# An mLSTM block rewritten: token-major values and gate, gate rows scanned during the projection, both directions on one state

## The diff under test

Values and output gate of the mLSTM are projected token-major (tokens on partitions, 512 outputs wide), in eight passes of 30 products in place of eight tiles of 48. Twenty small transfers spread the gate rows over 40 partitions, one for each direction, chunk and head, in the middle of the projection, and they are scanned there; a row of one value per direction, chunk and head carries the maxima from chunk to chunk. The recurrent part has five units, one for the context and one for each head, with forward and backward direction on the two halves of one state; the denominator is a 129th column beside the 128 of the numerator. Results stand token-major, are normalised unit by unit, and are turned and split while the next unit runs; the output projection starts when four of five units are through. The diff, cut to its core (the functions that it replaces stand above):

```diff
+def mlstm_plan():
+    plan = [("front", 0), ("weights", 0), ("gain", 0)]
+    for u in range(CHUNKS):
+        nxt = u + 1 < CHUNKS
+        plan += [("front", u + 1)] * nxt + [("states", u)] + [("flip", u - 1)] * (u > 0) + [("num", u)]
+        plan += [("hi", u - 1)] * (u > 0) + [("weights", u + 1)] * nxt + [("low", u - 1)] * (u > 0)
+        plan += [("gain", u + 1)] * nxt + [("divide", u), ("halves", u), ("sums", u), ("out", u)]
+    return plan + [("flip", CHUNKS - 1), ("hi", CHUNKS - 1), ("low", CHUNKS - 1)]
...
+        def pe_token_major(pe, chunk, which, i):
+            q = i % 2
+            pe.wait_ge(lo_done, chunk + 8 + 4 * which + i + 1)
+            for c in range(CHUNKS):
+                if i == 0 and which == 0:
+                    pe.wait_ge(proj_done, 6 if c < 4 else 8)
+                elif i == 0 and c >= 2:
+                    pe.wait_ge(l_vfill, c - 1)
+                for k in range(2):
+                    cols = slice(k * 512, (k + 1) * 512)
+                    for a, w in ((hx_hi, w_hi), (hx_hi, w_lo), (hx_lo, w_hi)):
+                        last = nc.tensor.matmul(ps[:, tok_bank(which, c), :], a[:, 2 * i + k, c * P:(c + 1) * P], w[:, q, cols],
+                                                start=i == 0 and k == 0 and a is hx_hi and w is w_hi,
+                                                stop=i == 3 and k == 1 and a is hx_lo)
+                if i == 3 and c < CHUNKS - 1:
+                    last.then_inc(tok_done, 1)
+            last.then_inc(w_used, 1)
...
-            pe.wait_ge(proj_done, 16)
-            pe.wait_ge(mix_loaded, 16 * 5)
+            pe_token_major(pe, chunk, 0, 0)
+            pe_token_major(pe, chunk, 0, 1)
+            pe_token_major(pe, chunk, 0, 2)
+            pe_rows_last(pe)
+            pe_token_major(pe, chunk, 0, 3)
+            pe_token_major(pe, chunk, 1, 0)
+            pe_rows_first(pe)
+            pe_token_major(pe, chunk, 1, 1)
+            pe_token_major(pe, chunk, 1, 2)
+            pe_rows_columns(pe)
+            pe_token_major(pe, chunk, 1, 3)
+            pe.wait_ge(l_vfill, 2 * CHUNKS)
...
+            def fill(which, c):
+                if c < CHUNKS - 1:
+                    act.wait_ge(tok_done, 4 * which + c + 1)
+                else:
+                    act.wait_ge(w_used, chunk + 12 + 4 * which)
+                src = ps[:, tok_bank(which, c), :]
+                if which == 0:
+                    nc.scalar.copy(v_m[:, c, :, 0:M_DV], src.rearrange("p (h v) -> p h v", v=M_DV)).then_inc(l_vfill, 1)
+                else:
+                    nc.scalar.activation(mo[:, c, :], src, ACT.Sigmoid).then_inc(l_vfill, 1)
             for b in range(8):
                 if b == 2:
...
+        def act_rows_sigmoid(act):
+            act.wait_ge(gates_moved, 16 * 20)
+            act.wait_ge(in_loaded, CONSTS)
+            rows = slice(0, GROWS)
+            link(act, act_chain, nc.scalar.activation(grow[rows, R_S, :], grow[rows, R_F, :], ACT.Abs, bias=row_bias[rows, 1:2]))
+            link(act, act_chain, nc.scalar.activation(grow[rows, R_S, :], grow[rows, R_S, :], ACT.Exp, scale=-1.0))
+            nc.scalar.activation(grow[rows, R_S, :], grow[rows, R_S, :], ACT.Ln, bias=one_col[rows, 0:1]).then_inc(r_soft, 1)
+            nc.scalar.copy(gstack[:], grow[:, R_ZERO:R_ZERO + 1, :].broadcast_to((P, 2, P))).then_inc(r_soft, 1)
+        def act_rows_columns(act):
+            act.wait_ge(r_turned, 3)
+            nc.scalar.copy(acol[:, 0:GROWS], ps[:, 7, 192:192 + GROWS])
+            col = ps[:, 7, 256:256 + GROWS]
+            for d in range(2):
+                nc.scalar.activation(floors[:, 0, :, d], col[:, 32 * d:32 * d + 4], ACT.Exp)
+                lat = col[:, 32 * d + 4:32 * d + 20].rearrange("p (j h) -> p h j", h=M_HEADS)
+                out = floors[:, 1:, :, d] if d == 0 else floors[:, 1:, ::-1, d]
+                ins = nc.scalar.activation(out, lat, ACT.Exp)
+            ins.then_inc(r_columns, 1)
...
+        def dve_rows_scan(dve):
+            rows = slice(0, GROWS)
...
+                                                                scalar=row_bias[rows, 0:1], in1=grow[rows, R_B, :],
+                                                                op0=ALU.add, op1=ALU.subtract))
+            for d in range(2):
+                ins = nc.vector.tensor_tensor_scan(out=sided(R_C, d), data0=sided(R_A, d), data1=sided(R_A, d),
+                                                   initial=NEG, op0=ALU.max, op1=ALU.max)
+            link(dve, dve_chain, ins)
+            for d in range(2):
+                r, last = slice(32 * d, 32 * d + 20), slice(P - 1, P) if d == 0 else slice(0, 1)
...
+        def dve_rows_stack(dve):
+            rows = slice(0, GROWS)
+            dve.wait_ge(r_turned, 2)
...
+            nc.vector.tensor_tensor(grow[rows, R_FLOOR, :], grow[rows, R_C, :], grow[rows, R_B, :], ALU.subtract)
+            nc.vector.tensor_scalar(grow[rows, R_F, :], grow[rows, R_C, :], r_first[rows, 0:1], None, ALU.add)
+            link(dve, dve_chain, nc.vector.tensor_copy(gstack[rows, 0, :], grow[rows, R_C, :]))
+            link(dve, dve_chain, nc.vector.tensor_copy(gstack[rows, 1, :], grow[rows, R_F, :]))
+            for j, row in enumerate((R_C, R_F)):
+                ins = nc.vector.tensor_tensor(gstack[64:64 + GROWS, j, :], grow[rows, row, :],
+                                              gstack[rows, j, :].bitcast(F32), ALU.subtract)
+            ins.then_inc(r_rows, 1)
...
+        def pe_mlstm(pe):
+            def spread(u, d, which, mask):
+                for j in range(4):
+                    h, c = ml_block(u, j)
+                    r = ml_row(d, h, c)
+                    ins = nc.tensor.matmul(ps[:, d, j * P:(j + 1) * P], pick[:, r:r + 1].broadcast_to((P, P)),
+                                           gstack[:, which, :], start=(j == 0), stop=(j == 3 and not mask))
+                if mask:
+                    ins = nc.tensor.matmul(ps[:, d, :], ident_b[:], causal_b[:, d].rearrange("p i q -> p (i q)"),
+                                           start=False, stop=True)
+                return ins
             pe.wait_ge(o_done, MLA_OUT)
...
+                                               mqk[rs, j, c * P:(c + 1) * P], start=True, stop=True)
+                ins.then_inc(l_turned, 1)
+            pe.wait_ge(l_kq, len(KQ_GROUPS))
+            pe.wait_ge(l_ktok, 1)
+            for kind, u in ML_PLAN:
+                two = u % 2
+                if kind == "front":
+                    for d in range(2):
+                        if u == 1:
+                            pe.wait_ge(l_decay, d + 1)
+                        elif u:
+                            pe.wait_ge(l_g, 2 * (u - 2) + d + 1)
+                        spread(u, d, 0, True).then_inc(l_arg, 1)
+                    for d in range(2 if u else 0):
+                        pe.wait_ge(l_decay, 2 * u + d + 1)
+                        spread(u, d, 1, False).then_inc(l_gsp, 1)
+                elif kind == "gain":
+                    pe.wait_ge(l_w, u + 1)
+                    if u:
+                        pe.wait_ge(l_state, u)
+                    if u >= 2:
+                        pe.wait_ge(mix_ready, u - 1)
+                    for j in range(4):
+                        h, c = ml_block(u, j)
+                        a = 129 * (j % 2)
+                        ins = nc.tensor.matmul(ps[:, 2 + j // 2, a:a + 129], k_w[:, two, j].rearrange("p d k -> p (d k)"),
+                                               v_m[:, c, h, :], start=(j % 2 == 0), stop=(j % 2 == 1))
+                    ins.then_inc(l_gain, 1)
+                elif kind == "num":
+                    pe.wait_ge(l_w, u + 1)
+                    pe.wait_ge(l_state, u + 1)
+                    if u:
+                        pe.wait_ge(l_hm, u)
+                    for j in range(4):
+                        h, c = ml_block(u, j)
+                        for d in range(2):
+                            out = ps[:, 4 + j, 129 * d:129 * d + 129]
+                            ins = nc.tensor.matmul(out, decay[:, two, d, j * P:(j + 1) * P], v_m[:, c, h, :],
+                                                   start=(d == 0), stop=(d == 1 and u == 0))
+                            if u:
+                                ins = nc.tensor.matmul(out, q_inter[:, two, j * P:(j + 1) * P], state[:, h, j, d, :],
+                                                       start=False, stop=(d == 1))
+                    ins.then_inc(l_num, 1)
+                elif kind == "flip" and u < CHUNKS - 1:
+                    pe.wait_ge(l_state, u + 2)
+                    pe_flip(pe, u)
...
+                cs, a = kq_chunks(two), kq_start(two, e)
+                nc.scalar.activation(kq[:, e::2, cs[0]:cs[-1] + 1, :].rearrange("p h c q -> p c h q"),
+                                     ps[:, kq_bank(two, e), a:a + 256 * len(cs)].rearrange("p (c h q) -> p c h q", h=2, q=P),
```

(194 more changed lines are left out.)

499 lines of the change are left out of this document (152 added, 347 removed).

## What the kernel has to compute

```python
q_a, kv_a, k_rope, mq, mk, mv, mo, mg = jnp.split(h @ w_in, EVEN_SPLIT_IDX, axis=-1)
...
def step(carry, inp):
    cm, nv, m = carry
    qc, kc, vc, li, lf = inp
    bcum = jnp.cumsum(lf, axis=-1)
    dmat = jnp.where(causal, bcum[..., :, None] - bcum[..., None, :] + li[..., None, :], NEG)
    inter = m[..., None] + bcum
    mt = jnp.maximum(inter, dmat.max(-1))
    w_inter = jnp.exp(inter - mt)
    a = jnp.einsum('bhtd,bhsd->bhts', qc, kc) * jnp.exp(dmat - mt[..., None])
    num = w_inter[..., None] * jnp.einsum('bhtd,bhde->bhte', qc, cm) + jnp.einsum('bhts,bhse->bhte', a, vc)
    den = w_inter * jnp.einsum('bhtd,bhd->bht', qc, nv) + a.sum(-1)
    hc = num / jnp.maximum(jnp.abs(den), jnp.exp(-mt))[..., None]
    m_new = mt[..., -1]
    w_s = jnp.exp(bcum[..., -1:] - bcum + li - m_new[..., None])
    w_c = jnp.exp(m + bcum[..., -1] - m_new)
    c_new = w_c[..., None, None] * cm + jnp.einsum('bhs,bhsd,bhse->bhde', w_s, kc, vc)
    n_new = w_c[..., None] * nv + jnp.einsum('bhs,bhsd->bhd', w_s, kc)
    return (c_new, n_new, m_new), hc
...
hm = h_f + fl(h_b)
hm = hm * lax.rsqrt(jnp.mean(hm * hm, -1, keepdims=True) + EPS)
hm = jnp.moveaxis(hm, 1, 2).reshape(bsz, t_len, M_HEADS * M_DV) * g_mout.astype(jnp.float32)
m_out = (jax.nn.sigmoid(mo.astype(jnp.float32)) * hm).astype(h.dtype)
y = jnp.concatenate([attn, m_out], -1) @ w_out
```

## The kernel as it stood

| what | us |
|---|---|
| median of 3 runs | 2959.61 (2959.53 to 2967.38) |
| profiled execution, its own time | 2956.75 |
| its span | 2955.0 |
| PE busy | 2723.0 (92%) |
| VectorE (DVE) busy | 1391.1 (47%) |
| ScalarE (ACT) busy | 908.1 (31%) |
| chain that ended last, by engine | PE 84%, DVE 10%, ACT 3% |

### Profiler output for the unedited kernel

The page is one execution under the profiler, slowest core; times in us unless marked ns, Lnnn a source line. Parts: engine busy times, 40 slices in busy tenths (PEclk is TensorE's granted clock), DMA queues, the critical chain, the costliest instruction groups (busy, mean ns, idle before and its releaser), DMA issues.

```text
span 2955.0 us, 41889 instructions
## 1 busy us (share of the span) xinstructions
PE 2723.0 (92%) x17533; PEld 2593.1 (88%) x17549; DVE 1391.1 (47%) x2078; ACT 908.1 (31%) x1255; POOL 6.0 (0%) x7
## 2 busy tenths in 40 slices
PE   3999999898868788999998999999899998999997
PEld 2999999795656588999997999999788897999997
DVE  7888321423356737775223654222555535232212
ACT  3333222434431143222223222222433334333221
POOL 0000000000000000000000000000000000000000
PEclk8999999899977799999999999999999999999999
DMA  5555222120000014553222342222120011222221
GB/s 225 199 200 198 76 79 73 69 74 4 1 10 1 16 50 163 187 178 114 83 69 92 122 159 75 80 79 75 63 84 19 1 44 46 75 74 75 86 71 65
DMA packets 71332, 255.12 MB, mean 86 GB/s; under 512 B 10572, under 2 KB 11788, under 8 KB 70720
## 3 DMA queue, kind: packets, MB, share of 16 engines
q1 hardware_dynamic: 71232, 253.75, 25.3%
HBM read 247.57 MB, written 3.49 MB: 85 GB/s over the span
## 4 chain that ended last, share of the span: by engine, by line
PE 84%; DVE 10%; ACT 3%; issue 1%; DMA 1%; SPq 1%; DVEq 0%; ACTq 0%
PE ps L1799 71%; PE ps L864 2%; PE ps L548 1%; PE ps L1827 1%; DVE hs L1301 1%; DVE xT L1769 1%; DVE y L1765 1%; PE ps L493 1%; PE ps L850 1%; DVE e_mx L648 1%; DVE w_lo L377 1%; ACT w_hi L371 1%; PE ps L853 1%; PE ps L852 1%; DVE ada_junk L1614 1%
## 5 line engine op out<-in xcount | busy, mean ns | idle before, releaser
L377 DVE TENSOR_TENSOR w_lo<-w_raw,w_hi 128x1024 fp32r<-128x1024 f32 (+1 forms) x284 | 372.9, 1315 | 1095.3 <-ACT w_hi L371 1095.0
L1799 PE MATMUL ps<-hx_hi,w_hi 128*128 128x320 f32 x3488 | 804.1, 312 | 72.4 <-DVE hx_lo L1668 57.1
L1799 PE MATMUL ps<-hx_lo,w_hi 128*128 128x320 f32 x3488 | 801.1, 311 | 0.0
L1799 PE MATMUL ps<-hx_hi,w_lo 128*128 128x320 f32 x3488 | 800.3, 311 | 0.0
L371 ACT CAST w_hi<-w_raw 128x1024 fp32r<-128x1024 f32 (+1 forms) x284 | 317.9, 1122 | 1339.6 <-PE ps L1799 1313.9
L1799 PEld LDWEIGHTS ps<-hx_hi,w_hi 128*128 128x128 f32 x3488 | 589.9, 190 | 77.8 <-issue 60.0
L1799 PEld LDWEIGHTS ps<-hx_lo,w_hi 128*128 128x128 f32 x3488 | 590.2, 190 | 0.0
L1799 PEld LDWEIGHTS ps<-hx_hi,w_lo 128*128 128x128 f32 x3488 | 589.7, 190 | 0.0
L1799 PE MATMUL ps<-hh_hi,w_hi 128*128 128x320 f32 x1408 | 320.8, 309 | 0.0
L1799 PE MATMUL ps<-hh_lo,w_hi 128*128 128x320 f32 x1408 | 320.5, 309 | 0.0
L1799 PE MATMUL ps<-hh_hi,w_lo 128*128 128x320 f32 x1408 | 320.5, 309 | 0.0
(11 more groups left out here) (270 smaller groups left out, 2300.9 us busy)
## 6 DMA issues: line engine op xcount, KB each, us to landing
w_raw<-in_ffn_gu SPq DMA_DIRECT2D x176, 512.0 KB, 3.3
ring_a<-in_ada_w SPq DMA_DIRECT2D x96, 512.0 KB, 4.5
w_raw<-in_ffn_dn SPq DMA_DIRECT2D x64, 704.0 KB, 4.0
ada_top<-in_ada_w SPq DMA_DIRECT2D x32, 512.0 KB, 4.8
w_raw<-in_even_in SPq DMA_DIRECT2D x16, 512.0 KB, 3.3
w_raw<-in_odd_in SPq DMA_DIRECT2D x12, 512.0 KB, 4.1
first_a<-in_ada_w SPq DMA_DIRECT2D x10, 512.0 KB, 11.8
w_raw<-in_even_out SPq DMA_DIRECT2D x8, 512.0 KB, 3.3
```

What stands on the lines that cost most here:

```text
L377: nc.vector.tensor_tensor(w_lo[:, slot, 0:tiles * P], w_raw[:, slot, 0:tiles * P], w_hi[:, slot, 0:tiles * P], ALU.subtract).then_inc(lo_d ...
L1799: last = nc.tensor.matmul(ps[:, out_bank + h, 0:TH], w, a[:, k, h * TH:(h + 1) * TH], start=(start and w is wh and a is hi), stop=(stop an ...
```

## Timing with the edit

The kernel now needs 3.2% less time.

| | before | after |
|---|---|---|
| median, us | 2961.69 (4 runs) | 2867.17 (4 runs) |
| ratio after / before | | 0.9678 (0.9657 to 0.9699) |
| span of the profiled execution, us | 2955.0 | 2874.1 |

The kernel is 94.5 us faster. The two profiled executions differ by only 81 us: in that of after the attention, which the change leaves alone, took 202.6 us at a mean granted clock of 0.80, in that of before 189.4 us at 0.88.

What follows compares the result with a forecast made beforehand. PE bounds the input projection, a chain of waits the recurrent part. Savings of 58 and 15 us less 3 of attention delay net about 70, with 3 more if PE's clock stays up: 2887 us, range 2862 to 2910.

Steps and rivals of the forecast that it cites:

- a stretch forecast too long by 39 us: From the attention's last piece to the output projection's first products: 132 us against 190 before, 58 saved.
- Gate rows under the projection: Gate rows, after the attention before, move under the projection, which has vector slack: 20 us leave the path.
- held the attention back: At the projection's end, mixing sigmoid and exponential delays the attention by perhaps 3 us.
- The projection: Input projection: 384 products of 309 ns (119 us) become 240 of 432 ns (104 us), 15 us saved.
- The unit: Recurrent part: one new unit, 32 matmul records, then narrow steps and a flip, takes 17 us.
- the narrow steps with their turn: Within a recurrent unit, after its matmul records: narrow steps of about 7 us and a flip of 1.
- the 32 numerator records: Matmul records within one recurrent unit: 32 of them take 8 to 11 us.
- Keys and the context unit: Start of the recurrent part after the attention: keys, first weights and unit zero take 33 us.
- four units: Recurrent units after unit zero: four take 68 us, so the output projection's products start 101 us after the attention.
- the 96 first products: Output projection: 96 products of 0.32 us take 31 us, the last unit's tail hidden under them.
- PE's clock: After the attention: 3 us more saved if PE's clock stays up without the gate rows' idle stretch.
- The way to lose: Row transfers and vector steps stall weight splits 4 us at each of eight chunks; units reach 34 us; near 2986 us.

## Afterwards

### Why the kernel got faster, and where the prediction's steps held

The change took 94.5 us off (2961.69 to 2867.17; the prediction was 2887, 72.6 less than the table's 2959.61, with a range of 2862 to 2910). Direction and range held. Several terms did not, and the largest misses have one source: a matmul record's mean duration was taken for the time that a product costs. That the total fell inside the range owes something to luck, as a stretch forecast too long by 39 us outweighed 15 us that were forecast and did not come.

**Main cause: the work on a serial cycle became narrow.** A unit of the recurrent part is one round through PE, VectorE and ScalarE in which each step waits for the one before; in the new kernel PE and VectorE are both idle for a third of it (busy for 37.8 and 35.7 of the 55.1 us behind the context unit's first step). What is taken from such a cycle is won in full, as long as no other work stands close behind. Largest of all is the division: before, ten times a 512-wide maximum, a second one and a reciprocal of 3.35 us; now a handful of columns, with a reciprocal of 0.20 us in the mean. With the wide form put back into the new kernel it took 2909.1 us, 42 of the 94.5, and a unit 23 us in place of 13.8. The same seen from the other side: in the old kernel a 0.69 us pass in place of the reciprocal alone gave 21 us, 1.9 of 2.66 a unit, since PE's spreads (products that copy a gate row to all partitions) came close behind. Second is the denominator as a 129th column: with matmuls of its own the kernel took 2881.7 us, 14.5 more.

**The rest is smaller, and one tempting reading is false.** A unit's time stayed at about 14 us (143.9 us for ten before) while ten became five, as if the count of round trips were all. But ten narrow units of one direction each took 2872.5 us, 5 more, 6.5 in the stretch from the attention's end to the end of the first products. Overlapping the last unit with the output projection is worth 10.0 us in that stretch (2875.3 us without), 2.0 of which had built up ahead of the last unit, in code that both kernels share; the other lengths are no surer than that. Put back one at a time, and if they add, these parts and the gate rows' 9.1 us (below) sum to 43.5 + 16.3 + 9.1 + 6.5 + 10.0 = 85 us of the 97 us by which that stretch shrank (190.2 to 93.2). Gate rows and keys shrank by 11.1 us, the units by 75.8, normalisation and first products by 10.1, so most of the rest lies in the units. What makes it up, with the spreads in rounded floats, the mask added on PE and the normalisation inside the units as candidates, was not taken apart.

**Gate rows under the projection, forecast to take 20 us off the path: far less.** In the old kernel keys and values were turned beside them, and PE's wait for the rows was 12.1 us. Behind the attention again, in the new narrow form, they cost 9.1 us there. And the hoist has a price: exponentials between sigmoids at the projection's end, with two ACT table loads of 1.28 us on the path, held the attention back: it started 4.9 us after the last product in place of 1.7, 3.2 us more (forecast: 3), and the products themselves took 1.1 us longer. The whole kernel with the rows put back took 2869.2 us, not told apart from the new one. The Trainium skill, page ScalarE: Activation LUTs, section What ACT_TABLE_LOAD costs, gives ~1283 ns for a load and ~1380 ns for a drain with it. The trace agrees on the load, 1.28 us each; the ACT operations before and behind each of the two were at most 0.02 us away, so the drain isn't seen here, and the measurement decides.

**The projection, forecast to gain 15 us: nothing.** It took 103.6 us from its first product to its last before (570.76 to 674.40) and 102.9 after (568.95 to 671.84); the first 144 products alone took 22.9 us before, at a granted clock of 0.93, and 21.4 after, at 1.00. The step took mean record durations, 309 ns for 320 columns and 432 for 512 (read from the attention; the projection's own records of 512 columns have 395), as the time a product costs. Records of neighbours overlap. By counts over a stretch the pitch is 147 ns and 236 ns, 0.46 ns a column in either form. The Trainium skill, page TensorE: Matmul & The Clock Gate, section Back-to-back issue gap, gives for 512 columns ~131 ns in a sustained stream of weight loads and products, and ~216 ns as the gap of an isolated one. The 236 ns here, for products of rounded floats at a granted clock of 1.00, lie above both, and the measurement decides.

**The unit, forecast at 17 us: 13.8.** The forecast's list of steps was that of the chain, and the narrow steps with their turn came to 8.9 us, near its 8. But the 32 numerator records were put at 8 to 11 us by their mean of 0.34 and took 5.0: the same error. Keys and the context unit took 23 us where 33 were forecast without a working, four units 55 where 68 were, and the 96 first products 15.4 where 31 were, at 0.32 us each, the same error once more. So this stretch came to 93.2 us, not 132, and the 39 us more than made up for the 15 that the projection did not give.

**PE's clock, forecast to give 3 us: not seen in the units.** The granted clock there was 0.76 before and 0.75 after. The first products behind them did run at 1.00 in place of 0.79 (84 in 12.3 us, against the last 44 before in 8.1); with the wait for the last unit put back, 90 of them took 14.8 us, so at least part of this comes with the overlap of the last unit.

**The way to lose, stalled weight splits and units of 34 us, did not come.** A unit took 13.8 us, and the projection ran with PE busy for 57.11 of 57.2 us in its last stretch, with the row transfers and scans beneath it.

### What to carry to other kernels

A stretch where no engine is full can still be bound: follow one round of its cycle in the chain, and make every step of it narrow, above all an expensive operation that runs on replicated columns. The mean duration of a matmul record is not its price; divide a back-to-back stretch by its count instead. When two designs are to be told apart, look at the trace of the rebuilt one first: it can be slow for a reason of its own.

### What the runs showed of the hardware that was not expected

- Matmuls whose operands alternate between 64 and 128 partitions lost the overlap of their weight loads: 0.23 us of idle time of the loads before each pair and 0.73 us a pair, against 0.43 with 128 partitions throughout, at a granted clock of 0.50 in both. Together with the clock, which stayed at 0.50, this made 32 us, more than four times what ten units cost by themselves.
- The unchanged attention took between 189.4 us, at a mean granted clock of 0.88, and 202.6 us, at 0.80: more spread than several of the parts measured here are worth. Such parts had to be read from stage lengths in the traces, not from whole times.
